# S5 parameter arithmetic spread over the second half of a layer's first column pair

**Profiler page.** The page is one execution under the profiler, slowest core; times in us unless marked ns, Lnnn a source line. Parts: engine busy times, 40 slices in busy tenths (PEclk is TensorE's granted clock), DMA queues, the critical chain, the costliest instruction groups (busy, mean ns, idle before and its releaser), DMA issues.

```text
span 2885.7 us, 55833 instructions
## 1 busy us (share of the span) xinstructions
PE 2804.3 (97%) x16152; PEld 2408.0 (83%) x16152; DVE 1994.3 (69%) x3284; ACT 1571.7 (54%) x2812; POOL 748.0 (26%) x813
## 2 busy tenths in 40 slices
PE   6999999999999999999999999999999999999997
PEld 4878888888888888888877788888888888888886
DVE  7799999755556567555568899986556555765555
ACT  5455555655566565444455555556566555644443
POOL 3155455400001023111123555552001010311111
PEclk9999999999999999999999999999999999999998
DMA  6665656655555546776745565655555555577765
GB/s 227 213 186 177 184 174 183 180 168 156 168 155 167 164 149 202 218 210 209 207 144 176 178 183 175 185 179 172 168 156 166 164 154 158 165 213 215 211 209 175
DMA packets 276412, 522.65 MB, mean 181 GB/s; under 512 B 30912, under 2 KB 33872, under 8 KB 275280
## 3 DMA queue, kind: packets, MB, share of 16 engines
q1 hardware_dynamic: 257360, 477.13, 54.9%
q10 hardware_dynamic: 18944, 44.18, 4.7%
HBM read 508.60 MB, written 16.78 MB: 182 GB/s over the span
## 4 chain that ended last, share of the span: by engine, by line
PE 44%; DVE 3%; issue 2%; ACT 1%; POOL 0%; DVEq 0%; ACTq 0%; POOLq 0%
PE ps L294 25%; PE ps L293 13%; PE ps L443 1%; DVE w L973 1%; PE ps L326 1%; PE ps L456 0%; PE ps L452 0%; PE ps L296 0%; DVE zb L1510 0%; PE ps L337 0%; DVE yy L1042 0%; ACT w L590 0%; PE ps L304 0%; DVE g L1036 0%; PE ps L465 0%
## 5 line engine op out<-in xcount | busy, mean ns | idle before, releaser
L294 PE MATMUL ps<-hb,w 128*128 128x512 f32 x5824 | 2049.6, 395 | 8.6 <-POOL hb L1540 6.1
L973 DVE TENSOR_TENSOR w<-raw,w 128x512 fp32r<-128x512 f32 x1760 | 1293.0, 741 | 793.7 <-ACT w L590 785.9
L590 ACT ACTIVATE w<-raw 128x512 fp32r<-128x512 f32 x1760 | 1092.7, 629 | 1034.3 <-PE ps L294 1032.7
L293 PE MATMUL ps<-hb,w 128*128 128x256 f32 x5690 | 1623.2, 285 | 21.5 <-DVE w L973 20.0
L294 PEld LDWEIGHTS ps<-hb,w 128*128 128x128 f32 x5824 | 1091.1, 188 | 251.2 <-issue 6.7
L293 PEld LDWEIGHTS ps<-hb,w 128*128 128x128 f32 x5690 | 1074.5, 189 | 69.0 <-DVE w L973 39.1
L294 PE MATMUL ps<-gl,w 128*128 128x512 f32 x640 | 226.5, 395 | 0.0
L1691 POOL TENSOR_TENSOR nf<-zb 128x256 f32 (+1 forms) x60 | 51.8, 864 | 537.2 <-DVE zb L1478 531.7
L294 PE MATMUL ps<-w,hb 128*128 128x512 f32 x512 | 179.2, 393 | 0.0
L293 PE MATMUL ps<-gl,w 128*128 128x256 f32 x560 | 156.5, 280 | 0.0
L1544 POOL TENSOR_TENSOR sx<-yl 128x256 f32<-128x256 f32 x16 | 15.6, 975 | 504.3 <-DVE yl L1344 504.3
(11 more groups left out here) (299 smaller groups left out, 2477.7 us busy)
## 6 DMA issues: line engine op xcount, KB each, us to landing
raw<-in_w SPq DMA_DIRECT2D x1763, 256.0 KB, 2.8
mlaw<-in_mlaw ACTq DMA_DIRECT2D x16, 768.0 KB, 4.2
mlaw<-in_mlaw ACTq DMA_DIRECT2D x16, 512.0 KB, 3.5
gate<-xres ACTq DMA_DIRECT2D x32, 256.0 KB, 4.2
xres<-zb ACTq DMA_DIRECT2D x32, 256.0 KB, 3.5
zb<-in_x SPq DMA_DIRECT2D x8, 512.0 KB, 7.4
xres<-in_x SPq DMA_DIRECT2D x4, 1024.0 KB, 6.4
s5w<-in_s5w ACTq DMA_DIRECT2D x16, 256.0 KB, 2.7
```

Source lines behind the costliest of these rows:

```text
L293: mm(acc[:, T:], a_lo, m_hi, start=False, stop=False, skip_group_check=True)
L294: last = mm(acc, a_hi, m_both, start=(k == 0), stop=(k == nk - 1), skip_group_check=True)
L590: A(w2[:, d, :, 0, :], raw[:, s, :, :], ACT.Copy).then_inc(hi_ready, 1)
L973: V.tensor_tensor(w2[:, d, :, 1, :], raw[:, s, :, :], w2[:, d, :, 0, :].bitcast(F), ALU.subtract).then_inc(w2_ready, 1)
```

**Starting point.**

| what | value |
|---|---|
| time, median of 3 | 2888.53 us (2886.73 to 2890.14) |
| profiled execution, its own time | 2887.51 us |
| its span | 2885.7 us |
| mean granted TensorE clock | 0.994 |
| TensorE busy (matmul) | 2804.3 us, 97% |
| VectorE busy | 1994.3 us, 69% |
| ScalarE busy | 1571.7 us, 54% |
| line 973, VectorE, 1760 times | 1293.0 us, 741 ns each |
| line 590, ScalarE, 1760 times | 1092.7 us, 629 ns each |

**Task.**

```python
dt = jnp.exp(log_dt.astype(f32))[:, None]
lam_bar = jnp.exp(lam * dt)                       # lam is complex
b_bar = ((lam_bar - 1.0) / lam)[..., None] * b_c
...
log_a = -LRU_C * r * jax.nn.softplus(-lam.astype(f32).reshape(LRU_BLOCKS, LRU_BLOCK_W))
```

**Modification.** The first half of the preparation (`lru_abs` to the second `square_up(5, 1, 5)`) moves from pair 1 to the second half of pair 0, behind chunks 16 to 30. What stays in pair 1 comes earlier: the turns behind chunk 0, the scales behind 4 and 6, the softplus behind 14; on ScalarE the exponential behind chunk 0 and the sines behind chunk 2.

```diff
@@ ScalarE @@
-                pre_pair(1, {4: [lam_exponent], 17: [turn_sines], 25: [lambda: s5_inputs(l * G8, 0)],
+                pre_pair(1, {0: [lam_exponent], 2: [turn_sines], 25: [lambda: s5_inputs(l * G8, 0)],
                              31: [lambda: s5_tables(l * G8, 0)]})
@@ VectorE @@
+                prep = {16: lru_abs, 18: s5_relu, 20: lambda: square_up(10, 2, 5), 22: lambda: square_up(10, 2, 5),
+                        24: s5_dt, 26: lambda: expm1_small(5, 4, 12, 1), 28: lambda: square_up(5, 1, 5),
+                        30: lambda: square_up(5, 1, 5)}
                 for c in range(CH_PAIR):
                     lo(n_l, c)
                     if c + 3 < CH_HALF:
                         h_mul(c + 3, l * 32)
+                    if c in prep:
+                        prep[c]()
                     if c == CH_HALF - 1:
                         dve.wait_ge(x_stored, 16 * (16 * l + 1))
...
-                pre_pair(1, {1: [lru_abs], 5: [s5_relu], 7: [lambda: square_up(10, 2, 5)],
-                             9: [lambda: square_up(10, 2, 5)], 10: [s5_dt], 11: [lambda: expm1_small(5, 4, 12, 1)],
-                             13: [lambda: square_up(5, 1, 5)], 14: [lambda: square_up(5, 1, 5)], 16: [s5_turns],
-                             18: [s5_scale], 20: [s5_scale2], 22: [lru_softplus]})
+                pre_pair(1, {0: [s5_turns], 4: [s5_scale], 6: [s5_scale2], 14: [lru_softplus]})
```

**Effect.** About level: a run takes 0.30% less time than it did.

| what | before | after |
|---|---|---|
| time, median of 7 runs each | 2886.93 us | 2878.85 us (2875.93 to 2880.38) |
| ratio of the times | | 0.9970, 95% interval 0.9960 to 0.9979 |
| span of the profiled execution | 2885.7 us | 2877.1 us |
| TensorE's waits for a low half of the weights, whole span | 23.0 us | 14.4 us |

What follows compares the result with a forecast made beforehand. TensorE was taken to bound the kernel, stopped by late low halves from VectorE. 4.5 less 0.7 gives 3.8 us per layer, 7.6 for two, cut to 7.2: 2881.3 us, between 2877.5 and 2886.5.

Steps and rivals of the forecast that it cites:

- the recoverable loss of pair 1: Pair 1, each layer: 29 chunks took 45.2 us against 40.3; about 4.9 lost, some 0.4 slower chunks, 4.5 recoverable.
- 10.6 us of small operations: Pair 0, 16 chunks: about 51 moved operations at 208 ns fit VectorE's 11.1 us idle time, almost no new stall.
- the softplus cost so much before: Pair 1: softplus, 118.38 to 122.39 us, was the largest part of the loss, entered with VectorE already about 1.3 us late.
- the lateness that TensorE forgives: Low halves are made three chunks ahead, so VectorE can be about 2.8 us late before TensorE stops.
- the price of the softplus: Pair 1: softplus stays one 4.0 us block but starts on time, so should cost 0.6 us and not 2.
- The 0.7 us per layer that the sum took off for remaining stalls: Taken off the 4.5 us per layer, leaving 3.8; the softplus in pair 1 was to cost 0.6 of it.
- The further 0.4 us taken off for later losses: Whole span, TensorE busy 97%: "a little" taken off for gain lost again later, from 7.6 to 7.2 us.
- The rival named for a slower kernel: Pair 0 and start of pair 1: delays stop TensorE 6 us per layer against 4.5, 2891.5 us; slower chance 0.03.

**Why the prediction was right, and where its sum was off.**

The main cause of the gain of 8.1 us: in pair 1 (the 32 chunks from about 83 and 1503 us on) TensorE no longer stands still for low halves of the weights that VectorE makes late. TensorE was busy 41.6 of 45 us there and is now busy all 45 us, in layer 0, and 41.9 and 45 in layer 1, with an unchanged sum of work (2804 us). Its waits for these halves there were 3.4 us in layer 0 and 3.1 us in layer 1, and none is left. The spacing of its chunks shows 4.6 and 4.4 us won there, 9.0 together; the span of the profiled execution became 8.6 us shorter.

Point by point:

- The prediction put the recoverable loss of pair 1 at 4.5 us per layer, from the time that 29 chunks took against 1.39 us each. That was right: over the same 29 chunks the two layers won 4.6 and 4.4 us. The waits that the view names, 3.4 and 3.1 us, were too low by a quarter or more: a delay of 0.2 us (two high halves 1.66 us apart instead of 1.41, at 95.09 and 96.75 us) stands in no row of waits, and the longest is given with 1.8 us where the high halves around it lie 3.5 us apart instead of 1.4. The spacing of a steady operation of another engine, which ticks with TensorE, was the better ruler.
- It said that 10.6 us of small operations fit into 11.1 us of VectorE's idle time in the second half of pair 0 without a stall. They did: VectorE rose from 11.3 to 19.1 of 22 us, TensorE stayed at 22. The 10.6 us, 51 operations at 208 ns, were too few: with the gaps between dependent operations the eight blocks take up 11.9 us of VectorE's order of time, more than the 11.1. They fit all the same, since low halves made one right after the other come every 0.60 us and not 0.69, and since VectorE may be late: its worst low half began 1.8 us late. No stall came by the spacing, not by the place: with the same eight steps behind eight chunks in a row TensorE lost 4.0 and 3.8 us there in the two layers, and the kernel took 2884.8 us.
- It said that the softplus cost so much before because VectorE came to it late from the steps ahead of it. That was right: the lateness adds up over pair 1. With only the first half of the steps moved and all others left at their old chunks the kernel took 2881.4 us, a gain of 6.0 us; the stalls before the softplus went, the one among the scales too, although no step from chunk 16 of pair 1 on had been touched. With only the softplus put four chunks later it took 2883.7 us, a gain of 3.7 us. So neither is the cause alone.
- It put the lateness that TensorE forgives at 2.8 us, two chunks' time. By the traces it is nearer 2.4. Before, the low half behind the softplus began at 122.39 us, 5.22 us after its high half (117.17) instead of 0.67, so 4.55 us late, and the high half four chunks on came 2.1 us late. With GpSimd held back until the softplus was over, 3.5 us of lateness cost 1.1 us. In the changed kernel the most is 2.2 us, behind the softplus; with the eight moved steps behind eight chunks in a row it was 5.3 us.
- The step that missed is the price of the softplus. The prediction took it over as "one block of 4.0 us", which "should cost 0.6 us" per layer even when entered on time. It measured 3.0 us, and cost nothing. The 4.0 us were not its own length. Before, GpSimd made its first turns (118.6 to 121.8 us) at the same time as VectorE's softplus (118.4 to 122.4 us), and seven operations of line 1137 took 2.18 us; with GpSimd held back until the softplus was over they took 1.38 us, the block 3.0 us, and the stall shrank by 1.0 us in layer 0. In the changed kernel GpSimd's turns (95.6 to 98.7 us) come well before the softplus, which begins at 103.4 us. Where they are now, they stretch three low halves from 0.69 to 0.88, 0.87 and 0.75 us, but VectorE has idle time there. Had the softplus kept its 4.0 us, it would have made VectorE some 3.2 us late, and by the lead of 2.4 us cost some 0.8 us per layer; that is an estimate from these rows, and no run shows it. The 0.7 us per layer that the sum took off for remaining stalls was therefore too much, 1.4 us for two layers. The further 0.4 us taken off for later losses is just what the span lacks, 8.6 us against 9.0 in pair 1, but that is luck: the 64 chunks from chunk 28 of pair 1 on, whose steps are the same in all six kernels measured here, took anything from 93.3 to 96.1 us in their profiled executions. The measured gain is 8.1 us against 7.2 forecast; the interval of the ratio allows 6.1 to 11.5 us, so this difference is told from the traces, not from the times.
- The rival named for a slower kernel was that the moved blocks and the table loads of ScalarE right after a bank is emptied would add up their delays and stop TensorE. The loads came where it placed them and did no harm: they took 1.28 us each from 83.55 and from 86.11 us, VectorE waited 1.41 us for a high half, and TensorE's lead took it.

The Trainium skill, page "SBUF — State Buffer", section "Who interferes with whom", says that a VectorE instruction with two SBUF inputs contends with a GpSimd instruction that reads SBUF. The trace agrees that the two disturb each other, at 0.88 us against 0.69 for a low half beside GpSimd. The Trainium skill's section "SBUF: two separate sides" of the same page, "SBUF — State Buffer", says that the one that starts first has the shared ports for its whole instruction and the other fully blocks. In this trace that fits some instructions and not others. Of the seven operations of line 1137 that took 2.18 us together, four took 0.17 us, as they do alone, and three took 0.41, 0.26 and 0.64 us. In VectorE's and GpSimd's order of time in the kernel before, one instruction a row:

```profile
119.53 0.48 POOL L1554 TENSOR_SCALAR nf<-kc,pgp 128x256 f32<-128x256 f32 x1
119.62 0.41 DVE L1137 SCALAR_TENSOR_TENSOR lru<-lru 128x8 f32<-128x8 f32 x1
...
120.10 0.86 POOL L1555 TENSOR_SCALAR nf<-nf 128x256 f32<-128x256 f32 x1
...
120.56 0.17 DVE L1137 SCALAR_TENSOR_TENSOR lru<-lru 128x8 f32<-128x8 f32 x1
...
121.05 0.73 POOL L1556 TENSOR_TENSOR nf<-nf,sx 128x256 f32<-128x256 f32 x1
121.17 0.64 DVE L1137 SCALAR_TENSOR_TENSOR lru<-lru 128x8 f32<-128x8 f32 x1
```

The first and the last of the three began within a GpSimd instruction and ended within 0.03 us of its end, as if they had been blocked until then; in layer 1 the same two took 0.39 and 0.64 us and did the same. But the one at 120.56 us, and another at 120.76, began and ended inside a GpSimd instruction and lost nothing, and the low half at 97.12 us of the changed kernel, begun 0.07 us after a GpSimd instruction of 0.86 us, took 0.87 us where it would have had to take about 1.5 if it had waited for the other's end. So here the measurement decides against full blocking as a rule for all; which instructions are held up stays open.

What stays open: how much of the last 1.8 us of stall at the softplus in layer 0 of the run with the first half moved alone is lateness and how much is GpSimd. GpSimd's share would be about 1.0 us, going by the run that held it back in the kernel before; the two changes were not run together.

**What to carry to other kernels.**

Side work on an engine that feeds the bottleneck costs nothing as long as its lateness stays under the lead of the pipeline: put the steps where that engine idles, give each block its idle time before the next one comes, and compare the longest block with the lead. When a block's length is taken from a trace, look at what GpSimd was doing beside it at that moment; in a new place it may be shorter or longer. And time a stall by the spacing of a regular operation over many rounds, since the list of waits showed too little of it here: 3.4 us of 4.6.

**What the runs showed of the hardware.**

- Dependent operations of VectorE on 128x8 floats follow each other every 0.20 us. Beside GpSimd's 128x256 operations seven of them took 0.31 us each on average, but unevenly: most kept their 0.17 us, and single ones took up to 0.64 us. A 128x512 subtraction took 0.69 us alone and 0.88 us beside them. It goes the other way too: GpSimd's first operation took 0.93 us beside the small operations and 1.75 us beside four such subtractions in a row, in the run that held GpSimd back:

```profile
121.92 1.75 POOL L1553 TENSOR_SCALAR sx<-kc,pgp 128x256 f32<-128x256 f32 x1 [0.72 <-POOLq L222]
```

- A switch of ScalarE's function cost 1.3 us here: the copy ends at 83.53, the load runs from 83.55 to 84.83, and the exponential begins at 84.84 us:

```profile
82.91 0.62 ACT L590 ACTIVATE w<-raw 128x512 fp32r<-128x512 f32 x1
83.55 1.28 ACT L689 ACT_TABLE_LOAD   x1
84.84 0.21 ACT L689 ACTIVATE lru<-lru 128x8 f32<-128x8 f32 x1
```

- TensorE's chunks come every 1.39 us in some stretches and every 1.41 us in others, at a granted clock of 1.00 in both. Which stretch has which differs between the runs; no run here explains it. It is worth at most 0.4 us over 16 chunks.
